# Layer 0 begins on half of the modulation, early row sums join PSUM at the layer's end, and the router is reordered

## The edit

Three places change. (1) Layer 0's modulation blocks are taken in the order 0, 2, 1, 3. x is loaded behind the first block and turned before the second. Chunks 4 to 7 of x are copied out of PSUM unmodulated, chunks 0 to 3 are modulated as soon as blocks 0 and 2 are in columns, and six qkv groups begin with the four chunks that are ready, between the work on blocks 1 and 3; chunks 4 to 7 are then modulated in place, and the groups' second halves follow. The weights of the first eight groups no longer come through the ring but in four loads of 1 MB into buffers that are free then. (2) The logits are folded after the first half tile of token rows; the sigmoid is called once on a dummy before, and its real call stands ahead of all token copies. The places come from three wide products instead of six narrow ones, and the totals go to a bank of their own with their own signal. (3) At a layer's end VectorE only adds the two rows; TensorE adds the sum to the returned half in PSUM through a product with the identity, and the scaled residual joins in the halves' addition. SP waits for the last rows before it loads layer 1's first blocks.

```diff
+        early = [[ap.rearrange("p (k n) -> p k n", k=4) for ap in halves]
+                 for halves in ((shared[:, 0:2048], shared[:, 2048:4096]), (gate[:, :], gla_in[:, 0:2048]))]
...
+            def early_qkv(held, half, ms):
+                for m in ms:
+                    if half == 0:
+                        held[m] = take(pe, ("qkv", 0, m))
+                    ps, ready = held[m]
+                    pe.wait_ge(sem(f"early{m // 4}{half}_in"), 16)
+                    for k in range(4):
+                        mm = pe.matmul(ps[:, 0:TOK], early[m // 4][half][:, k, m % 4 * P:(m % 4 + 1) * P], xtv[:, half * 4 + k, :],
+                                       start=(half == k == 0), stop=(half == 1 and k == 3))
+                    if half:
+                        mm.then_inc(ready, 1)
...
                 if l == 0:
-                    for j in range(4):
-                        mod_rows(0, j)
-                        mod_columns(0, j)
...
+                    mod_rows(0, 0)
+                    mod_columns(0, 0)
+                    transpose_x(0, 0, (4, 5, 6, 7, 0, 1, 2, 3))
+                    mod_rows(0, 2)
+                    mod_columns(0, 2)
...
+                    held, spare = {}, (turn[0] + 6) % turning[0]
+                    for k in (2, 3):
+                        drained(pe, ("xt", 0, 0, k))
+                    early_qkv(held, 0, range(0, 2))
+                    mod_rows(0, 1, spare)
+                    early_qkv(held, 0, range(2, 3))
+                    pe.wait_ge(sem("mod_first"), 1)
+                    mod_columns(0, 1)
+                    early_qkv(held, 0, range(3, 4))
+                    mod_rows(0, 3, spare)
+                    early_qkv(held, 0, range(4, 5))
+                    mod_columns(0, 3)
+                    early_qkv(held, 0, range(5, 6))
+                    ps, ready = take(pe, "ln_columns", spare)
...
+                    pe.wait_ge(sem("x_modulated"), 4)
+                    early_qkv(held, 1, range(0, 6))
+                    for half in range(2):
+                        early_qkv(held, half, range(6, 7))
+                    for half in range(2):
+                        early_qkv(held, half, range(7, 8))
-                for m in range(12):
+                for m in range(8 if l == 0 else 0, 12):
...
-                    if t == 0:
-                        fold_tokens(("router", l), l * 2 + 2)
+                        if t == half == 0:
+                            fold_tokens(("router", l), l * 2 + 2)
...
+                pe.matmul(ps[:, 0:T * E], c("tri0"), chosen, start=True, stop=False)
+                for t in range(1, T):
+                    mm = pe.matmul(ps[:, t * E:T * E], c("ones"), chosen[:, 0:(T - t) * E], start=False, stop=(t == T - 1))
+                mm.then_inc(ready, 1)
+                ps, ready = take(pe, ("totals", l))
                 for t in range(T):
-                    for t2 in range(t + 1):
-                        pe.matmul(ps[:, t * E:(t + 1) * E], c("tri0" if t2 == t else "ones"),
-                                  chosen[:, t2 * E:(t2 + 1) * E], start=(t2 == 0), stop=(t2 == t))
-                for t in range(T):
-                    mm = pe.matmul(ps[:, T * E:(T + 1) * E], c("ones"), chosen[:, t * E:(t + 1) * E],
+                    mm = pe.matmul(ps[0:1, 0:E], c("ones", 0, 1), chosen[:, t * E:(t + 1) * E],
                                    start=(t == 0), stop=(t == T - 1))
                 mm.then_inc(ready, 1)
...
-                    pe.wait_ge(sem("expert_hot_set"), l + 1)
-                    used(pe, "out", q, 1)
                     for k in range(2 * T):
+                        t, cut = k // 2, slice(k % 2 * W5, (k % 2 + 1) * W5)
...
+                        if k % 2 == 0:
+                            pe.wait_ge(sem("rows_summed"), l * T + t + 1)
+                        pe.matmul(ps[:, :], c("ident"), yacc[:, t, cut], start=True, stop=False)
+                        if k == 0:
+                            pe.wait_ge(sem("expert_hot_set"), l + 1)
+                            used(pe, "out", q, 1)
+                        pe.matmul(ps[:, :], hott[:, t * P:(t + 1) * P], oe[:, cut], start=False, stop=True)\
...
-                    if l == 0 and n == RING:
+                    if l == 0 and n == 1:
                         sp.dma_start(xv[:, 0, :], a["x_prompt"][0]).then_inc(sem("x_in"), 16)
...
+                    if l == 0 and n == 2:
+                        early_load(0, 0)
+                    if l == 0 and n == 4:
+                        early_load(1, 0)
+                        early_load(0, 1)
+                        early_load(1, 1)
...
+                sp.wait_ge(sem(f"expert_sum{T - 1}_in"), 32 * (l + 1))
...
                 modulate(l, 1)
+                act.activation(col(RTR, 1), c("ident", 0, 1), ACT.Sigmoid)
                 narrow_in(l * 2 + 2)
+                ps, free = full(act, ("router", l))
+                act.activation(col(RTR, 48), ps[:, 0:48], ACT.Sigmoid).then_inc(free, 1)
...
-                    link(dve.tensor_tensor(yacc[:, t, :], yacc[:, t, :], second[t], ALU.add))
-                    link(dve.tensor_tensor(yacc[:, t, :], yacc[:, t, :], gatev[:, min(t, 1), :], ALU.mult))
-                    link(dve.scalar_tensor_tensor(out=xv[:, t, :], in0=xv[:, t, :], scalar=ALPHA, in1=yacc[:, t, :], op0=ALU.mult, op1=ALU.add))
+                    dve.tensor_tensor(yacc[:, t, :], yacc[:, t, :], second[t], ALU.add).then_inc(sem("rows_summed"), 1)
...
-                        link(dve.tensor_tensor(xv[:, t, cuts[half]], xv[:, t, cuts[half]], yacc[:, t, cuts[half]], ALU.add))
+                        link(dve.scalar_tensor_tensor(out=xv[:, t, cuts[half]], in0=xv[:, t, cuts[half]], scalar=ALPHA,
+                                                      in1=yacc[:, t, cuts[half]], op0=ALU.mult, op1=ALU.add))
```

More of the change, by code:

```diff
@@ L471, in tokens_product, with transpose_x @@
                     mm.then_inc(ready, 1)
-            def transpose_x(l, which):
-                for k in range(KC):
+            def transpose_x(l, which, ks=range(KC)):
+                for k in ks:
                     ps, ready = take(pe, ("xt", l, which, k))
                     for t in range(T):
-                        if k == 0:
+                        if k == ks[0]:
                             n = (l * 2 + which) * T
@@ L485, in transpose_x @@
                     mm.then_inc(ready, 1)
-                for k in (KC - 2, KC - 1):
-                    drained(pe, ("xt", l, which, k))
+                if l or which:
+                    for k in (KC - 2, KC - 1):
+                        drained(pe, ("xt", l, which, k))
             def finish_branch(l, br):
@@ L1139, in load, with early_load @@
                 sp.dma_start((ring_dn if name == "branch" else ring_in)[slot], source[name](l, j)).then_inc(slot_in[slot], 16)
+            def early_load(j, half):
+                sp.dma_start(early[j][half], source["qkv"](0, j)[:, half * 4:(half + 1) * 4, :]).then_inc(sem(f"early{j}{half}_in"), 16)
             def load_part(l, j, u, e):
@@ L1483, in modulate @@
                 shift, scale = (0, 8) if which == 0 else (24, 32)
-                if l == which == 0:
+                first = l == which == 0
+                if first:
+                    mod_rows_in(0, 0)
+                    for k in (5, 7):
+                        ps, free = full(act, ("xt", l, which, k))
+                        act.activation(xtv[:, k, :], ps[:, 0:TOK], ACT.Copy).then_inc(free, 1)
+                    mod_rows_in(0, 2)
                     act.wait_ge(sem("mod_first"), 1)
@@ L1487, in modulate @@
                     act.wait_ge(sem("mod_out"), (None, 2, 1, 3)[l * 2 + which])
-                for k in range(1, KC, 2):
+                for k in range(1, 4 if first else KC, 2):
                     ps, free = full(act, ("xt", l, which, k))
@@ L1499, in _ @@
             for l in range(DEPTH):
-                if l == 0:
-                    for j in range(4):
-                        mod_rows_in(0, j)
                 modulate(l, 0)
@@ L1693, in _ @@
                         act.activation(htok_rows[:, t, half], ps[:, :].rearrange("p (c k) -> p c k", k=KC), ACT.Copy).then_inc(free, 1)
-                    if t == 0:
-                        ps, free = full(act, ("router", l))
-                        act.activation(col(RTR, 48), ps[:, 0:48], ACT.Sigmoid).then_inc(free, 1)
                 before = before_layer(act, l)
@@ L1771, in modulate @@
                 shift, scale = (0, 8) if which == 0 else (24, 32)
-                if l == which == 0:
+                first = l == which == 0
+                if first:
+                    for k in (4, 6):
+                        ps, free = full(dve, ("xt", l, which, k))
+                        dve.tensor_copy(xtv[:, k, :], ps[:, 0:TOK]).then_inc(free, 1)
+                    dve.wait_ge(sem("mod_first_done"), 1)
+                    first_columns(0)
                     dve.wait_ge(sem("mod_first"), 1)
```

(21 more changed lines are left out.)

45 lines of the change are left out of this document (27 added, 18 removed).

## What the kernel has to compute

```python
mod = silu(cond) @ w_mod[l] + b_mod[l]            # one row for the context, one for the latent tokens
shift1, scale1, gate1, shift2, scale2, gate2 = split(mod, 6)
u = x * (1 + scale1) + shift1
# one projection u @ w_in feeds three mixers (gated DeltaNet, GLA, differential attention) and merge gates
x = layernorm(ALPHA * x + gate1 * mixed)
h = x * (1 + scale2) + shift2
scores = sigmoid(h @ router_w)                     # 16 experts in 4 groups; best group, two experts in it
f = sum over the two chosen experts of weight * (silu(h @ Wg) * (h @ Wu)) @ Wd
x = layernorm(ALPHA * x + gate2 * f)
```

## Where the time went without the edit

| | |
|---|---|
| device time | 2093.17 us, median of 3 runs (2092.14 to 2097.1) |
| profiled execution | 2094.04 us, its span 2092.3 us |
| TensorE | busy 1860.1 us (89%), 7727 matmul records, as many weight loads |
| VectorE, ScalarE, GpSimd | 871.9, 426.5, 222.3 us |
| DMA | 393.17 MB, 188 GB/s over the span |
| mean granted TensorE clock | 0.958 of full |

### One profiled run, no edit

How to read it: one execution, slowest core, us unless ns; L and a number is a source line. 1 busy time by engine, 2 the same in 40 slices (tenths; PEclk the granted TensorE clock), 3 DMA queues, 4 the chain that set the end, 5 groups by cost and what they waited for, 6 DMA issues and landing times.

```text
span 2092.3 us, 20958 instructions
## 1 busy us (share of the span) xinstructions
PE 1860.1 (89%) x7727; PEld 997.5 (48%) x7727; DVE 871.9 (42%) x1865; ACT 426.5 (20%) x799; POOL 222.3 (11%) x237
## 2 busy tenths in 40 slices
PE   6999999999999969879599999999999996978983
PEld 3546666445444434225264666654544444424541
DVE  1527756734365540000563677574533134000006
ACT  1131143133000221111123212413400022111111
POOL 2223321000000000000001333100000000000000
PEclk8999999999999979999899999999999997999996
DMA  9530011353445569989822011126235336998393
GB/s 335 204 124 20 21 56 46 124 178 111 172 166 195 201 224 419 422 370 380 342 67 73 32 41 56 46 95 207 102 121 201 109 145 227 422 421 325 149 420 151
DMA packets 108572, 393.17 MB, mean 188 GB/s; under 512 B 6562, under 2 KB 6946, under 8 KB 83792
## 3 DMA queue, kind: packets, MB, share of 16 engines
q1 hardware_dynamic: 97456, 355.74, 45.0%
q0 software_dynamic: 11040, 36.43, 4.8%
HBM read 369.06 MB, written 23.08 MB: 187 GB/s over the span
## 4 chain that ended last, share of the span: by engine, by line
PE 66%; DMA 15%; DVE 10%; ACT 4%; issue 3%; SPq 1%; POOL 1%; DVEq 0%; POOLq 0%; ACTq 0%
PE bank L469 21%; DMA s_gla<-in_exp_w_up 9%; PE bank L1043 8%; PE bank L640 6%; PE bank L592 6%; PE bank L952 6%; PE bank L1064 3%; DMA ring<-in_exp_w_gate 2%; PE bank L868 2%; PE bank L656 2%; DMA qkvp<-token_rows,row_index 1%; DMA shared<-expert_rows 1%; DMA expert_rows<-shared,row_home 1%; PE bank L890 1%; PE bank L507 1%
## 5 line engine op out<-in xcount | busy, mean ns | idle before, releaser
L469 PE MATMUL bank<-ring,xt_gla 128*128 128x512 f32 x1152 | 499.8, 593 | 2.8 <-ACT xt_gla L1684 1.9
L469 PEld LDWEIGHTS bank<-ring,xt_gla 128*128 128x128 f32 x1152 | 217.4, 190 | 274.1 <-issue 271.6
L1043 PE MATMUL bank<-ring,shared 128*64 128x512 f32 x960 | 219.6, 604 | 18.4 <-POOLq L1406 17.1
L1043 PEld LDWEIGHTS bank<-ring,shared 128*64 128x64 f32 x960 | 105.1, 139 | 114.9 <-issue 42.4
L2320 DVE TENSOR_TENSOR shared<-shared,bank 128x512 f32<-128x512 f32 x20 | 21.1, 1054 | 322.7 <-PE bank L1043 322.7
L1064 PE MATMUL bank<-xt_gla,shared 128*64 128x512 f32 x320 | 141.9, 596 | 0.7 <-POOLq L1406 0.7
L640 PE MATMUL bank<-shared 128*128 128x128 f32 x1024 | 128.2, 281 | 10.1 <-DVE shared L1999 8.9
L640 PEld LDWEIGHTS bank<-shared 128*128 128x128 f32 x1024 | 121.3, 191 | 23.0 <-DVE shared L1999 15.0
L592 PE MATMUL bank<-xt_gla,ring 128*128 128x384 f32 x384 | 124.3, 486 | 2.1 <-DVE xt_gla L1780 2.1
L952 PE MATMUL bank<-ring,qkvp 128*128 128x512 f32 x288 | 125.0, 593 | 0.0
L1834 DVE SCALAR_TENSOR_TENSOR xt_gla<-ring,scol,xt_gla 128x512 f32<-128x512 f32 x168 | 112.3, 746 | 0.0
(11 more groups left out here) (386 smaller groups left out, 2281.4 us busy)
## 6 DMA issues: line engine op xcount, KB each, us to landing
ring<-in_w_in SPq DMA_DIRECT2D x32, 2048.0 KB, 11.4
ring<-in_exp_w_gate SPq DMA_DIRECT2D x64, 1024.0 KB, 15.4
ring<-in_w_mod SPq DMA_DIRECT2D x24, 2048.0 KB, 8.3
ring<-in_exp_w_up SPq DMA_DIRECT2D x32, 1024.0 KB, 18.4
xt_gla<-in_exp_w_down SPq DMA_DIRECT2D x32, 1024.0 KB, 21.9
s_gla<-in_exp_w_up SPq DMA_DIRECT2D x16, 1024.0 KB, 23.2
qkvp<-in_exp_w_down SPq DMA_DIRECT2D x16, 1024.0 KB, 20.1
xt_gla<-in_exp_w_up SPq DMA_DIRECT2D x16, 1024.0 KB, 19.8
```

The lines of the kernel that those rows point to most:

```text
L469: mm = pe.matmul(ps[:, 0:width], xtv[:, k, t * P:(t + 1) * P], w_of(k), start=(k == 0), stop=(k == KC - 1))
L1043: mm = pe.matmul(ps[u * SLOTS:(u + 1) * SLOTS, :], xg[:, at:at + SLOTS], w[u][:, k, :], start=(part == k == 0), stop=(part == 1 and k == 3))
```

## Expected

The prediction took the chain to be 66% TensorE, with VectorE holding it in the router and at layer ends. Start -6.8, router -2.0 and layer ends -10.2 gave -19.0 from 2094.04: 2075.0 us, range 2066 to 2084.

## On the chip

Faster: a run takes 1.2% less time than it did.

| | before | after |
|---|---|---|
| device time | 2092.65 us (4 runs, 2086.44 to 2097.1) | 2066.15 us (4 runs, 2061.4 to 2079.41) |
| ratio | | 0.9882, 95% interval 0.9853 to 0.9911 |
| a second series, 6 runs | 2093.32 us | 2067.26 us, 0.9878 (0.9854 to 0.9902) |
| profiled execution, span | 2094.04, 2092.3 us | 2064.38, 2062.3 us |

A forecast was written before the change was run, and what follows sets the result against it.

The forecast's parts named there:

- Start: Start of layer 0: first qkv product at 28.0 us instead of 43.81, qkv's end at 99.2 instead of 105.97, -6.8 us.
- the transposes need 5.38 us: Start of layer 0: TensorE turns x from 16.55 to 21.93 us, ahead of block 2's row product.
- Router: Router of both layers: gather issued sooner, -1.2 us in layer 0 and -0.8 in layer 1, together -2.0.
- The release by the copies: Router: the gather also waits for the token copies in memory, leaving 1.6 us to gain in layer 0, 1.2 in layer 1.
- I take 0.4 off: Router: 0.4 us less gain per layer, as the gather runs closer behind the 1 MB that SP issues there.
- Layer ends: Ends of both layers: six VectorE operations of 1.26 us leave, halves' products begin sooner, together -10.2 us.
- Sum: Whole kernel: -6.8 - 2.0 - 10.2 = -19.0 us, giving 2075.0 us.
- rival B: Router: token copies land as early as the row index, meeting less of the weights; router -10.2, 2066.8 us; chance 0.08.
- A: Start: clock low, block 2 and its columns at 1.2 GHz, two falls; start only -2.0, 2079.8 us; chance 0.17.
- C: Behind qkv: something with its own pace ends last and the start's gain is given back; 2081.8 us; chance 0.08.
- D: TensorE stays at 1.2 GHz where the change mixes waits and small products into its stream; slower, 2110.5 us; chance 0.05.
- E: All three places: the edits move work that was covered anyway; about 2093 us; chance 0.04.

The follow-up runs named there:

- the start alone: Only the first part of the change (layer 0 begins on blocks 0 and 2) put into the kernel before: ratio 0.9933 to the kernel before.
- router alone: Only the second part of the change (router) put into the kernel before: ratio 1.0003 to the kernel before.
- the held loads: Changed kernel, but SP issues the first pair's three last loads (3 MB) only after the first gather landed, both layers: 2056.17 us, ratio 0.9835 to the kernel before.
- its pair of traces: Changed kernel against the same with the turn of x moved behind block 2's columns; the latter took 2074.47 us, ratio 0.992 to the kernel before.
- the dummy transposes: Changed kernel plus 16 transposes behind block 2's columns, in TensorE's wait for the first modulated chunks: 2067.72 us, ratio 0.9883 to the kernel before.

## Afterwards

### Why the prediction held, step by step

- **Start**, -6.8 forecast. Old start: qkv's end at 103.94 to 105.97 in five traces, mean 104.5; new start: 95.56 to 97.19 in six, mean 96.1: -8.3 (the forecast's own end was 99.2). The mis-sized term is "the transposes need 5.38 us", with the 1.87 of the columns ahead of them: the clock was up before block 0's columns, so these took 1.05 and the turn 2.82, and block 2's transfer, forecast at 19.8 and in at 20.1, ended last instead. That is chance, which the trace of before could not tell; in the trace of the start alone the turn took 4.19 and TensorE did not wait for block 2. Block 2 at the upper level, the add and the two chunks (2.06 us for 2.4): as written. One fall came, as forecast, and cost 1.7 us for 2.3. From the first product to qkv's end 70.1 us, forecast 71.2.
- **Router**, -2.0 forecast, -0.4 found: with the old router (four traces) the first product behind the gather starts 26.4 us after the logits in layer 0 and 26.1 in layer 1, with the new one (changed kernel twice, router alone) 26.1 and 26.0. The row index came 5.0 us sooner in layer 0 (5.5 forecast) and 3.5 in layer 1 (4.7); the forecast's 2.65 for the places is 2.72 by its own terms. The release by the copies came as written. The step that failed is "I take 0.4 off": with SP's load 0.85 us ahead of it the gather of layer 0 took 1.2 us longer to land and lost nearly all of the 1.3 by which it was issued sooner.
- **Layer ends**, -10.2 forecast, -5.3 and -5.4 at VectorE's first returned half, about -11 with what follows (5.8 to layer 1's first qkv product, 5.4 to the end of the run). TensorE's halves came every 1.7 us and were waiting; the last row load ends last now. Mechanism and size as written.
- **Sum**, -19.0 forecast, -19.7 by the stages. That these two are so close is partly luck: start and ends gave more than their terms, the router less. The times say -24.7 and -25.5. The rest, 5 to 6 us, may go with the clock in unchanged stretches (traces with the old start average some 4 us more there in each layer, which is more than is missing), for which the forecast had no term; this is argued, not shown. The measured 2066.15 us is within 1 us of rival B's 2066.8, though B's mechanism did not come: the time alone would have named the wrong cause.
- **Rivals.** A fell (block 2 ran at the upper level, one fall). B did not come by itself, since the copies kept landing late; the held loads made it true. C fell: the chain stays on TensorE behind qkv. D fell: in the mixed stretch from 32.9 to 49 us the row products took 1.92 us. E fell.

### What to carry to other kernels

When two conditions release the same instruction and end within 2 us of each other, shortening one shows nothing: find out what delays the other (here weights on the same DMA engines, which nobody needed yet) and change both. Put work that needs no new data into a wait of TensorE in front of a long product; it can pay twice, by itself and by the clock of what follows (here the early turn of x, 6.3 us in its pair of traces, and the dummy transposes, 1.7). And compare stages from their own first event over several traces: clock falls in unchanged code moved single traces here by more than the router's whole term.

### What was not expected of the hardware

- TensorE's fall to 1.2 GHz behind one and the same wait of 2.23 us came in six of fourteen traces of programs that are alike there, at 4.7 us.
- At the start of a run the granted clock reads 1.00 while the durations are those of the lower level. Windows (columns as in the earlier trace rows) and timeline of the kernel before, TensorE:

```profile
14.00:20.00 6.00, 5.34 (x24) 1.00 1.05 387
...
16.46 3.64 PE L507 MATMUL bank<-ring,scol 128*32 128x512 f32 x16
```

  The same product takes 1.92 us late in the run. In the changed kernel the first product took 3.29 us at a reading of 1.00, and from 14.87 us on the durations fit that reading. At the start the duration told the level, not the reading.
- The first gather of layer 0 took 4.8 to 5.1 us to land in the three traces with held loads and 5.7 to 6.2 in the six with 1 MB of weights issued 0.85 us ahead of it. In the five with the old router, where that load went out 2.4 to 3.2 us ahead, it took 4.6 to 5.0.
